# Last down tile of the first feed-forward and the mLSTM key projection in two halves of 256 tokens

**Trace summary.** How to read it: one execution, slowest core, us unless ns; L and a number is a source line. 1 busy time by engine, 2 the same in 40 slices (tenths; PEclk the granted TensorE clock), 3 DMA queues, 4 the chain that set the end, 5 groups by cost and what they waited for, 6 DMA issues and landing times.

```text
span 846.3 us, 9658 instructions; the slowest of 8 cores (843.2 to 846.3 us)
## 1 busy us (share of the span) xinstructions
PE 802.7 (95%) x3623; PEld 646.8 (76%) x3623; DVE 554.2 (65%) x694; ACT 467.6 (55%) x659; POOL 4.2 (0%) x20
## 2 busy tenths in 40 slices
PE   5999999999999999979999998999899998879995
PEld 4888888888888888868988886888688887656662
DVE  4575444444443222248795578999889998688886
ACT  5452222222223222334549368888798888777865
POOL 0000000000000000000000001000000000000000
PEclk9999999999999999999999999999999999989998
DMA  7523233323334233342647978999999999999992
GB/s 205 174 76 102 97 100 100 100 99 100 100 87 118 88 96 110 100 141 85 206 168 206 286 233 258 323 336 321 336 319 335 320 330 316 335 321 333 330 318 72
DMA packets 50799, 170.95 MB, mean 202 GB/s; under 512 B 5432, under 2 KB 8760, under 8 KB 50752
## 3 DMA queue, kind: packets, MB, share of 16 engines
q1 hardware_dynamic: 50752, 170.33, 63.1%
HBM read 170.05 MB, written 0.26 MB: 201 GB/s over the span
## 4 chain that ended last, share of the span: by engine, by line
PE 86%; DVE 6%; ACT 3%; DMA 3%; issue 1%; SPq 0%; DVEq 0%; ACTq 0%
PE ps L1661 77%; PE ps L1667 3%; DMA deep_x_lo<-stream 2%; DVE w_lo L1138 2%; PE ps L1962 2%; ACT w_hi L709 1%; PE ps L1774 1%; PE ps L1980 1%; DVE xt L1470 1%; DMA consts<-consts_in 1%; PE ps L1788 1%; DVE tail_lo L1138 1%; DVE xs_lo L1510 0%; DVE fold L1532 0%; ACT b_p L1060 0%
## 5 line engine op out<-in xcount | busy, mean ns | idle before, releaser
L1138 DVE TENSOR_TENSOR w_lo<-raw,w_hi 128x1024 fp32r<-128x1024 f32 (+1 forms) x113 | 133.7, 1203 | 82.7 <-ACT w_hi L709 81.7
L1661 PE MATMUL ps<-x_hi,w_hi 128*128 128x512 f32 (+1 forms) x416 | 160.4, 386 | 12.4 <-DVE x_lo L1165 12.3
L1661 PE MATMUL ps<-x_hi,w_lo 128*128 128x512 f32 (+1 forms) x416 | 159.7, 384 | 0.0
L1661 PE MATMUL ps<-x_lo,w_hi 128*128 128x512 f32 (+1 forms) x416 | 159.5, 383 | 0.0
L709 ACT ACTIVATE w_hi<-raw 128x1024 fp32r<-128x1024 f32 (+1 forms) x113 | 114.8, 1041 | 77.8 <-PE ps L1661 73.0
L1661 PEld LDWEIGHTS ps<-x_hi,w_hi 128*128 128x128 f32 x416 | 79.1, 190 | 28.1 <-issue 12.9
L1661 PEld LDWEIGHTS ps<-x_lo,w_hi 128*128 128x128 f32 x416 | 79.2, 190 | 15.4
L1661 PEld LDWEIGHTS ps<-x_hi,w_lo 128*128 128x128 f32 x416 | 79.2, 191 | 15.2
L1661 PE MATMUL ps<-w_hi,xs_hi 128*128 128x512 f32 (+1 forms) x180 | 72.9, 405 | 4.1 <-DVE xs_lo L1510 2.3
L1661 PE MATMUL ps<-w_hi,xs_lo 128*128 128x512 f32 (+1 forms) x180 | 70.4, 391 | 0.0
L1219 DVE TENSOR_TENSOR tb<-ps,rs 128x512 f32<-128x512 f32 x22 | 15.2, 689 | 84.2 <-PE ps L1661 84.2
(11 more groups left out here) (277 smaller groups left out, 1438.4 us busy)
## 6 DMA issues: line engine op xcount, KB each, us to landing
raw<-stream SPq DMA_DIRECT2D x69, 512.0 KB, 8.4
deep_mix<-stream SPq DMA_DIRECT2D x54, 512.0 KB, 18.5
raw<-gate_up SPq DMA_DIRECT2D x41, 512.0 KB, 4.2
deep_x<-stream SPq DMA_DIRECT2D x36, 512.0 KB, 18.5
deep_x_hi<-stream SPq DMA_DIRECT2D x36, 512.0 KB, 18.5
deep_x_lo<-stream SPq DMA_DIRECT2D x36, 512.0 KB, 18.6
spare<-stream SPq DMA_DIRECT2D x18, 512.0 KB, 18.5
raw<-down SPq DMA_DIRECT2D x16, 512.0 KB, 3.7
```

The lines of the kernel that those rows point to most:

```text
L1138: dve.tensor_tensor(lo[:, at, cols], src[:, cols], hi[:, at, cols].bitcast(F32), ALU.subtract).then_inc(lo_split, 1)
L1661: ins = pe.matmul(dst, lhs, rhs, start=start and n == 0, stop=stop and n == 2)
```

**Starting point.**

- time, median of 3 runs: 851.31 us (849.32 to 920.18)
- profiled execution, its time: 848.14 us
- its span on the slowest core: 846.3 us
- spans of the eight cores: 843.2 to 846.3 us
- TensorE matmul busy: 802.7 us (95%)
- TensorE weight load busy: 646.8 us (76%)
- VectorE busy: 554.2 us (65%)
- ScalarE busy: 467.6 us (55%)
- chain that ended last: PE 86%, DVE 6%, ACT 3%, DMA 3%

**Computes.**

```python
# x: (1, 512, 1024), D_FF = 2816; layer 0 is shown up to the mixer's input
f1 = swiglu(rmsnorm(x, g[0]), w_gate, w_up, w_down)
x = x + 0.5 * rmsnorm(f1, g[1])        # needs the mean square of f1 over all 1024 features of a token
hm = rmsnorm(x, g[2])
y = mlstm_mixer(hm, ...)               # starts with hm @ w_in: queries, keys, values, output gate, gates
x = x + rmsnorm(y, g[3])
# then a second swiglu, and layer 1 (swiglu, windowed attention, swiglu) in the same manner
```

**Patch.** The down tile d = 7 is computed for tokens 0 to 255 (bank 6) and then for tokens 256 to 511 (bank 5); its weights pass through TensorE twice. Squares, sum, square root, reciprocal and spread are done for each half of the tokens; the first half's small matmuls stand inside the second half of the down tile, the second half's inside the key steps. VectorE and ScalarE make x_hi and x_lo for the first half of the tokens, k by k, and then for the second. Three key units take those blocks in halves; the fourth follows with all 512 tokens at once.

```diff
+HALF = T // 2
+HALVES_OF = (slice(0, HALF), slice(HALF, T))
+LAST_DOWN_BANK = (6, 5)
...
@@ ScalarE, end of first_ffn @@
+                last_half(0)
+                sqrt_half(0)
+                split_hi(B_M + 1)
+                input_hi(0, 0)
+                input_hi(1, 0)
+                input_hi(2, 0)
+                split_hi(B_M + 2)
+                input_hi(3, 0)
+                last_half(1)
+                input_hi(4, 0)
+                sqrt_half(1)
                 split_hi(B_M + 3)
-                sqrt_stat(1)
+                for k in range(5, KT):
+                    input_hi(k, 0)
...
@@ VectorE, end of first_ffn @@
+                add_half(0)
+                stat_half(0)
+                rcol_half(0)
+                split_lo(B_M + 1)
+                scale_y(0, 0)
+                for k in range(KT):
+                    add_y(k, 0)
+                    if k + 1 < KT:
+                        scale_y(k + 1, 0)
+                    rest_x(k, 0)
+                    if k == 2:
+                        split_lo(B_M + 2)
+                    if k == 3:
+                        add_half(1)
+                    if k == 4:
+                        stat_half(1)
+                        rcol_half(1)
+                    if k == 5:
+                        split_lo(B_M + 3)
...
@@ VectorE, residual @@
+                scale_y(0, 1)
                 for k in range(KT):
+                    add_y(k, 1)
                     if k + 1 < KT:
+                        scale_y(k + 1, 1)
+                    rest_x(k, 1)
                     if k == 0:
                         split_lo(B_M + M_GATE)
...
@@ TensorE, down_units @@
+                        ins = three(ps[:, bank, toks], weights(u)[0], block_cols(u, f - at), H, (ALL, f, toks),
                                     f == 0, f == FT - 1)
+                        if done == "second":
+                            if f == 4:
+                                sums_of_half(0)
+                            if f == 8:
+                                spread_half(0)
...
@@ TensorE, end of first_ffn @@
-                for d in range(KT):
-                    down_tile(d)
-                sum_squares(16)
-                spread(2)
+                for d in range(KT - 1):
+                    down_units(d, DOWN_BANK[d % 4], slice(0, T), "whole")
+                down_units(KT - 1, LAST_DOWN_BANK[0], HALVES_OF[0], "first")
+                down_units(KT - 1, LAST_DOWN_BANK[1], HALVES_OF[1], "second")
...
@@ TensorE, mlstm @@
-                pe.wait_ge(lo_split, ub + M_K + 4)
+                def key_tiles(k, h, tiles):
+                    pe.wait_ge(in_lo, KT * h + k + 1)
+                    for c in tiles:
+                        if k == 0 and h == 0:
+                            pe.wait_ge(lo_split, ub + M_K + c + 1)
+                        ins = three(ps[:, K_BANKS[c], HALVES_OF[h]], weights(ub + M_K + c)[0],
+                                    block_cols(ub + M_K + c, k), X, (ALL, k, HALVES_OF[h]), k == 0, k == KT - 1)
+                        if h and k == KT - 1:
+                            ins.then_inc(unit_used, 1)
+
                 for k in range(KT):
-                    pe.wait_ge(in_lo, k + 1)
-                    for c in range(KT // 2):
-                        ins = three(ps[:, K_BANKS[c], :], weights(ub + M_K + c)[0], block_cols(ub + M_K + c, k), X,
-                                    (ALL, k), k == 0, k == KT - 1)
-                        if k == KT - 1:
-                            ins.then_inc(unit_used, 1)
-                pe.wait_ge(x_new, KT)
+                    key_tiles(k, 0, range(3))
+                    if k == 0:
+                        sums_of_half(1)
+                    if k == 2:
+                        spread_half(1)
+                for k in range(KT):
+                    key_tiles(k, 1, range(3))
+                unit(ub + M_K + 3, K_BANKS[3])
+                pe.wait_ge(x_new, 2 * KT)
```

More of the change, by code:

```diff
@@ L172 @@
 STAT = 7
+STAT_B = 4
+HALF = T // 2
+HALVES_OF = (slice(0, HALF), slice(HALF, T))
+LAST_DOWN_BANK = (6, 5)
 FIRST_BANKS = (4, 5, 6, 3)
@@ L392, in build @@
         acc_cleared = sem("acc_cleared")
+        sq_half = sem("sq_half")
+        acc_half = sem("acc_half")
+        half_used = sem("half_used")
         stat_sum = sem("stat_sum")
@@ L720, in square, with input_hi @@
                 act.activation(sq[:, q % 2, :], src, ACT.Square).then_inc(sq_ready, 1)
[L722 to L726, removed]
+            def input_hi(k, h):
+                act.wait_ge(x_new, KT * h + k + 1)
+                g, toks = gain_col(0, 2, k), HALVES_OF[h]
+                act.activation(x_hi[:, k, toks], x[:, k, toks], ACT.Copy, scale=consts[:, g:g + 1]).then_inc(in_hi, 1)
             def input_squares(s):
@@ L738, in sqrt_stat, with sqrt_half @@
                 act.activation(root[:, :], ms[:, :], ACT.Sqrt).then_inc(root_ready, 1)
+            def sqrt_half(h):
+                act.wait_ge(ms_ready, h + 2)
+                act.activation(root[:, 2 * h:2 * h + 2], ms[:, 2 * h:2 * h + 2], ACT.Sqrt).then_inc(root_ready, 1)
             def keep_rs(s):
-                act.wait_ge(bcast_ready, 2 * s + 1)
+                act.wait_ge(bcast_ready, 3 * s + 1)
                 act.activation(rs[:, :], ps[:, STAT, :], ACT.Copy).then_inc(rs_ready, 1)
@@ L748, in output_tile, with last_half @@
                 act.activation(y_ffn[:, d, :], src, ACT.Copy, scale=half_gain[:, col:col + 1]).then_inc(y_ready, 1)
+            def last_half(h):
+                d, toks = KT - 1, HALVES_OF[h]
+                if h == 0:
+                    act.wait_ge(half_used, 1)
+                    act.wait_ge(acc_done, 14)
+                else:
+                    act.wait_ge(unit_used, B_M)
+                src, col = ps[:, LAST_DOWN_BANK[h], toks], gain_col(0, 1, d)
+                act.activation(sq[:, 1, toks], src, ACT.Square).then_inc(*((sq_ready, 1) if h else (sq_half, 1)))
+                act.activation(y_ffn[:, d, toks], src, ACT.Copy,
+                               scale=half_gain[:, col:col + 1]).then_inc(y_ready, 1)
             def hidden(c):
@@ L783, in first_ffn @@
                     for b in range(len(DOWN)):
-                        split_hi(2 * FT + len(DOWN) * (d + 1) + b)
+                        if d < KT - 1 or b == 0:
+                            split_hi(2 * FT + len(DOWN) * (d + 1) + b)
                     if d == KT - 1:
                         act.activation(gate_b15[:, 1:2], ones[:, 0:1], ACT.Sqrt)
-                    output_tile(d)
+                    if d < KT - 1:
+                        output_tile(d)
+                last_half(0)
[9 more added lines that the diff above has]
+                sqrt_half(1)
                 split_hi(B_M + 3)
-                sqrt_stat(1)
+                for k in range(5, KT):
+                    input_hi(k, 0)
             def keep_v(half, tt):
@@ L795, in keep_v @@
                 act.wait_ge(k_silu, KT // 2)
-                act.wait_ge(rcol_ready, 3)
+                act.wait_ge(rcol_ready, 4)
                 act.activation(m_v[:, tt, 4 * half:4 * half + 4, 0:DV],
@@ L865, in mlstm @@
                 for k in range(KT):
-                    input_hi(k)
+                    input_hi(k, 1)
                     if k == 0:
@@ L875, in mlstm @@
                                ACT.Copy).then_inc(xt_kept, 1)
-                sqrt_stat(2)
+                sqrt_stat(3)
                 split_hi(ub + M_Q + 1)
@@ L1162, in start_lo_tile, with input_lo @@
                 input_lo(gain_col(0, 0, k), k, op_lo)
-            def input_lo(g, k, done):
-                dve.scalar_tensor_tensor(out=x_lo[:, k, :], in0=x[:, k, :], scalar=consts[:, g:g + 1],
-                                         in1=x_hi[:, k, :].bitcast(F32), op0=ALU.mult,
+            def input_lo(g, k, done, toks=slice(0, T)):
+                dve.scalar_tensor_tensor(out=x_lo[:, k, toks], in0=x[:, k, toks], scalar=consts[:, g:g + 1],
+                                         in1=x_hi[:, k, toks].bitcast(F32), op0=ALU.mult,
@@ L1167, in input_lo, with scale_y @@
                                          op1=ALU.subtract).then_inc(done, 1)
-            def scale_y(k):
-                dve.tensor_tensor(y_ffn[:, k, :], y_ffn[:, k, :], ps[:, STAT, :], ALU.mult).then_inc(y_scaled, 1)
+            def scale_y(k, h):
+                dve.wait_ge(bcast_ready, h + 2)
+                dve.wait_ge(y_ready, KT + h)
+                toks = HALVES_OF[h]
+                dve.tensor_tensor(y_ffn[:, k, toks], y_ffn[:, k, toks], ps[:, (STAT, STAT_B)[h], toks],
+                                  ALU.mult).then_inc(y_scaled, 1)
@@ new lines, in add_y, with rest_x, stat_half @@
+            def add_y(k, h):
+                n, toks = KT * h + k, HALVES_OF[h]
+                dve.wait_ge(y_scaled, n + 1)
+                dve.tensor_tensor(x[:, k, toks], x[:, k, toks], y_ffn[:, k, toks], ALU.add).then_inc(x_new, 1)
+            def rest_x(k, h):
```

(90 more changed lines are left out.)

**Predicted.** The prediction took TensorE as the limit before and the vector chain after: sixteen 1.45 us steps, 5 us between them and the bare fourth unit end the keys near 406.9, 3 us later, giving 854 us, range 847 to 859.

**After the run.** About level: a run takes 0.5% more time than it did.

The changed kernel took 854.76 us (median of 7 runs, 852.67 to 906.45), the kernel before 851.31 us on the same chip (7 runs); the ratio is 1.005, 95% interval 1.0034 to 1.0065. A second set of runs gave 852.77 against 848.96 us, ratio 1.0045 (1.0028 to 1.0062). So the change costs about 4 us. In some executions cores of one die run at a lower granted clock and take longer, as in the run of 906.45 us; the medians in this text are over all runs, the ratios over the undisturbed ones. The profiled execution's span was 853.0 us on its slowest core, and 848.1 to 853.0 over the eight.

A forecast was written before the change was run, and what follows sets the result against it.

The forecast's parts named there:

- The keys can start near 373.6: Between last down tile and keys: hiding half 0's statistics behind half 1 lets key matmuls start near 373.6, not 380.01.
- A half matmul takes 0.115 us, about 1 us in all: On TensorE: a 256-column matmul should take about 0.115 us; twice as many matmuls cost about 1 us.
- The half step takes 1.45 us: Vector chain of add, x_hi, x_lo at 256 columns: 1.45 us per half step, against 1.03 for nine half matmuls.
- Splits and the second half's statistics put 5 us between the steps, and the last x_lo comes near 400.4: Vector chain in the keys: splits and second-half statistics add 5 us; last x_lo comes near 400.4, not 396.7.
- 1 us of matmuls and the bare fourth unit of 5.45 us follow; keys end near 406.9: Behind the last x_lo: 1 us of matmuls, then the fourth unit's 24 matmuls, 5.45 us; keys end near 406.9.
- Waits of 3 and 1.5 us early on, hidden mostly by the vector pace: Early keys: TensorE waits some 3 us for the third unit's split, the acc wait is 1.5 us; mostly hidden.
- Keys end near 406.9 instead of 404.0, and what lies behind moves with them: End of the keys: 3 us later than before, near 406.9 against 404.0, and everything behind shifts with it.
- The other side of the forecast: In the keys: VectorE and ScalarE overlap better, half step 1.1 us, TensorE limits, keys end near 401, 848 us; no chance given.

**Why the prediction was right.**

The forecast was 854 us, 3 us slower, in a range of 847 to 859; measured were 854.76 against 851.31 us, ratio 1.005 (1.0034 to 1.0065).

The main cause of the outcome is the vector chain. To hide 8 us of statistics the change cuts eight steps of 512 tokens into sixteen of 256, and a half step costs 1.47 us where a whole one cost 2.21: two halves are 0.72 us dearer, 5.8 us over eight. The splits of weights and the second half's statistics, which had for the most part stood ahead of the first step, now stand between the steps too, so from the first add to the end of the last x_lo the chain takes 29.5 us where it took 19.2: 10.3 us more, against 8.1 us by which its first add comes earlier (2.4 us ahead of the last down matmul, and not 5.7 behind it). Before the change the chain was not the limit: TensorE had no gap from 384.5 to 402 us, and worked on for 7.3 us behind the last x_lo. Now it waits for the chain. When only the additions in that chain were cut to one column (0.42 to 0.15 us), with nothing of TensorE's work changed, the time from the last down matmul to the end of the keys (the first transpose of x) fell from 33.8 to 29.8 us. Most of the rest of the loss lies ahead of this: the down tile in halves takes 1.7 us longer.

Most steps held; the count of the work between the steps, the keys' end before the change and two sums did not. Point by point:

- *The keys can start near 373.6.* The first key matmul started at 373.78, 0.12 us behind the last down matmul instead of 8.12. This gain was real. The forecast's reading of the gap before was slightly off: 8.12 us less the matmul's own 0.23 are 7.9 us and not 7.7; the idle part, 3.21 + 1.51 + 0.70 = 5.4 us, was right.
- *A half matmul takes 0.115 us, about 1 us in all.* It took 0.120 (distance of starts), against 0.227 for 512 columns. The down tile cost 132 x 0.120 - 66 x 0.227 = 0.9 us more, and 0.8 us for the small matmuls that now stand inside it; with the tile and its statistics alone in halves the whole kernel took 0.7 us more than before, which is within the scatter of the runs. On this the Trainium skill, page "VectorE: DVE Perf Modes", section on the TRN2 errata, has 6 + columns cycles at 2.4 GHz; that is 0.109 and 0.216 us by estimate. The measured distances are 0.011 us above both, and they decide.
- *The half step takes 1.45 us.* It took 1.47 us: add 0.42, x_hi 0.51, x_lo 0.48, and handovers. From 512 to 256 columns the add fell from 0.686 to 0.418 us, x_lo from 0.752 to 0.484 and x_hi from 0.724 to 0.508; half the columns save 0.27, 0.27 and 0.22 us and not half of each. The Trainium skill, same page and section, says that an fp32 tensor_tensor takes (columns + 151) cycles at 0.96 GHz and that small tiles pay a fixed latency each; by estimate that is 0.424 and 0.691 us, with which the adds here agree.
- *Splits and the second half's statistics put 5 us between the steps, and the last x_lo comes near 400.4.* The terms as written (371.1 + 23.2 + 5) add up to 399.3 and not to 400.4: the items between the steps were sized too small by 1 us, and that the stated 400.4 fits the measured start of the last x_lo, 400.24, is luck, as 1.1 us of it stands in no term. Measured from the first add at 371.25 to the end of the last x_lo at 400.72 are 29.5 us, of which 16 x 1.47 = 23.5 are steps and 6.0 the rest (the three splits, by the distances of the adds around them, 1.6, 1.4 and 1.6).
- *1 us of matmuls and the bare fourth unit of 5.45 us follow; keys end near 406.9.* The fourth unit ran from 401.94 to 407.42. Taken block by block inside the second half's steps it made the same interval 3.0 us shorter (30.8), but then the squares of x were late and 1.2 us of it turned into a wait right behind.
- *Waits of 3 and 1.5 us early on, hidden mostly by the vector pace.* They measured 2.75 and 1.18 us. When the third unit's split and the second half's statistics came two steps earlier, the first wait vanished and the clock fell later and less (core 0: 1.00 from 374 to 388 and 0.93 from 374 to 398, against 0.76 and 0.86 in the changed kernel). TensorE then waited for x_lo later, 1.26 us at 384.3 and 1.75 at 390.8, and the interval still took 33.5 us; that kernel was 1.0035 (1.0022 to 1.0048) of the one before.
- *Keys end near 406.9 instead of 404.0, and what lies behind moves with them.* Over the eight cores the keys now end between 406.2 and 407.4, median 406.9. The step that was off is the value before: 404.0 was read from the slowest core, the cores lie from 401.4 to 404.0 with a median of 402.7. So the keys' end moved by 2.9 to 5.5 us core by core, median 4.2, and the time by 0.5%, 4 us, not 3. By the medians 2.2 us of this lie ahead of the last down matmul and 1.9 behind it. On core 1 the profiled execution lost a further 2 to 3 us near its end, from 771.7 us on (81.4 us, where the other cores took 76.3 to 79.8); why is not known.

The other side of the forecast, a half step of 1.1 us and TensorE as the limit, did not occur. The kernel with the one-column additions and the fourth unit in the steps comes nearest to it, with a step of 1.20 us: 848.19 us against 848.96. Even there the down halves and half steps only break even with the kernel before.

**What to carry to other kernels.**

Cutting a tile in two to hide the latency between stages pays for the engine that idles, but the engines that make the operands pay the fixed part of each operation twice: here add, x_hi and x_lo at half the width cost 61 to 70% of the whole. Work out the chain's step at the new width before the overlap, and compare it with what the consumer needs for the step (1.47 us against 9 x 0.12 = 1.08 here). Work taken out of the paced steps to be done in one piece behind them stands bare there: of the 5.5 us of the fourth unit, 3.0 were saved by taking it back into the steps, and 1.5 of these were lost again to the sum of squares, which is waited for at that place anyway.

**What the runs showed that was not expected.**

An early wait and a clock fall are nearly free where another engine sets the pace. In the changed kernel, core 1, TensorE was busy for 1.4 of the 4 us from 376 to 380, and from 380.4 to 382 its matmuls of 256 columns came 0.21 us apart instead of 0.12, the 1.2 GHz level. From 374 to 398 the granted clock was 0.93 on this core and 0.86 on the other seven, yet the time from the last down matmul to the end of the keys was 33.8 us on all eight: core 1 waited 1.69 us for the x_lo of the second half's first step, core 0 only 0.30. In the kernel with the third unit's split and the second half's statistics two steps earlier the clock stayed at 1.00, that is 2.4 GHz, from 374 to 388 and fell behind that (0.83 from 388 to 398, core 0), and the interval was only 0.3 us shorter.

Where TensorE is the limit, the same fall has its price. In the kernel before, the interval was 31.6 us on the four cores with 0.93 from 374 to 398 and 32.2 to 32.4 on the four with 0.86. In the kernel with the one-column additions and the fourth unit in the steps it was 28.4 us on the core with 1.00 from 374 to 388, 28.6 to 28.7 on six with 0.88 and 29.9 on the one with 0.76.

Where in the kernel the chip's clock falls differed between chips: on one, four cores ran late stages (600 to 800 us, core 2) at a granted clock of 0.83 to 0.84 and ended near 859 us, while the other four ended near 842, in the kernel with one-column additions. Why is left open.
